# SBUF tiles placed on 32-byte instead of 64-byte boundaries in a two-block transformer kernel

## The edit

Sizes are rounded up to a multiple of 32 bytes instead of 64. The first address is still rounded to 64.

```diff
-LINE = 64
 CHUNK = 2048
...
-        base = [(nc.sbuf_base + LINE - 1) // LINE * LINE]
+        base = [(nc.sbuf_base + 63) // 64 * 64]
 
         def at(name, cols, dt=F32, offset=None, parts=P):
 
             if offset is None:
                 offset = base[0]
-                base[0] += (cols * 4 + LINE - 1) // LINE * LINE
+                base[0] += (cols * 4 + 31) // 32 * 32
...
         def u(name, cols, dt=F32, parts=P):
             o = here[0]
-            here[0] += (cols * 4 + LINE - 1) // LINE * LINE
+            here[0] += (cols * 4 + 31) // 32 * 32
```

## The program it belongs to

```python
def reference(...):
    x = first_block(x, ...)        # attention with T5 bias + RG-LRU, then conv-gated FFN
    return second_block(x, c, ...) # neighbourhood attention + SwiGLU, then MLA + MoE

def _moe(h, w_router, w_gu, w_down):          # h: 256 tokens x 1024
    probs = jax.nn.softmax((hf @ w_router).astype(jnp.float32), axis=-1)
    vals, idx = lax.top_k(probs, TOP_K)       # 2 of 8 experts
    wts = vals / jnp.sum(vals, axis=-1, keepdims=True)
    ...
    for e in range(N_EXPERTS):                # w_gu[e]: 1024 x 3584, w_down[e]: 1792 x 1024
        y = y + combine[:, e:e + 1] * _swiglu(hf, w_gu[e], w_down[e])
    return y.reshape(B, S, D)
```

## Where the time went without the edit

| | |
|---|---|
| median of 3 runs | 1275.03 us (1273.2 to 1277.62) |
| profiled execution, its own time | 1273.2 us |
| its span in the profile | 1271.0 us, 20171 instructions |
| mean granted TensorE clock | 0.996 of full speed |
| busy | PE 97%, PEld 86%, DVE 80%, ACT 62%, POOL 7% |
| chain that ended last | PE 68%, DVE 13%, DMA 5%, issue 4%, ACT 4% |
| DMA | 369.09 MB, mean 290 GB/s |

### Profiler output for the unedited kernel

How to read it: one execution, slowest core, us unless ns; L and a number is a source line. 1 busy time by engine, 2 the same in 40 slices (tenths; PEclk the granted TensorE clock), 3 DMA queues, 4 the chain that set the end, 5 groups by cost and what they waited for, 6 DMA issues and landing times.

```text
span 1271.0 us, 20171 instructions
## 1 busy us (share of the span) xinstructions
PE 1229.8 (97%) x7626; PEld 1095.1 (86%) x7626; DVE 1021.7 (80%) x1099; ACT 782.6 (62%) x997; POOL 92.5 (7%) x111
## 2 busy tenths in 40 slices
PE   6989999999999999999999999999999999999995
PEld 5978999987988799998888678898989898989884
DVE  6888799986765577776847569889898989898997
ACT  5775666544555454443436656777777777777774
POOL 0020000000572100000001302000000000000020
PEclk9999999999999999999999999999999999999998
DMA  9963897678954569988984139999999999999992
GB/s 310 340 236 104 300 323 264 225 283 262 250 164 166 170 215 329 308 299 335 352 267 160 48 116 379 397 392 366 390 353 394 356 406 347 407 346 406 345 410 95
DMA packets 163839, 369.09 MB, mean 290 GB/s; under 512 B 24405, under 2 KB 96416, under 8 KB 157368
## 3 DMA queue, kind: packets, MB, share of 16 engines
q1 hardware_dynamic: 157201, 350.72, 77.3%
q10 hardware_dynamic: 5094, 12.11, 2.7%
q0 software_dynamic: 1472, 5.28, 1.1%
HBM read 360.72 MB, written 14.70 MB: 295 GB/s over the span
## 4 chain that ended last, share of the span: by engine, by line
PE 68%; DVE 13%; DMA 5%; issue 4%; ACT 4%; SPq 3%; POOL 2%; ACTq 0%; DVEq 0%
PE ps L1308 19%; PE ps L774 7%; PE ps L776 7%; PE ps L775 7%; PE ps L1335 6%; PE ps L787 3%; PE ps L789 3%; PE ps L791 3%; DVE wlo L1893 3%; SPq L690 2%; PE ps L839 2%; PE ps L847 2%; DVE alo L1893 2%; DVE wlo L1886 2%; DVE acc_ends L1987 1%
## 5 line engine op out<-in xcount | busy, mean ns | idle before, releaser
L1373 ACT ACTIVATE whi<-raw 128x1024 fp32r<-128x1024 f32 x190 | 197.0, 1057 | 165.3 <-PE ps L776 109.1
L1886 DVE TENSOR_TENSOR wlo<-raw,whi 128x1024 fp32r<-128x1024 f32 x190 | 233.9, 1258 | 79.9 <-ACT whi L1373 77.0
L774 PE MATMUL ps<-ahi,whi 128*128 128x256 f32 x864 | 247.1, 286 | 2.9 <-DVE alo L1918 2.7
L776 PE MATMUL ps<-ahi,wlo 128*128 128x256 f32 x864 | 245.2, 284 | 0.0
L775 PE MATMUL ps<-alo,whi 128*128 128x256 f32 x864 | 245.1, 284 | 0.0
L1893 DVE TENSOR_TENSOR wlo<-raw,whi 128x1792 fp32r<-128x1792 f32 (+1 forms) x96 | 199.3, 2089 | 22.7 <-ACT whi L1386 22.3
L1386 ACT ACTIVATE whi<-raw 128x1792 fp32r<-128x1792 f32 (+1 forms) x96 | 167.1, 1755 | 53.7 <-PE ps L1308 25.2
L774 PEld LDWEIGHTS ps<-ahi,whi 128*128 128x128 f32 x864 | 166.6, 193 | 4.4 <-issue 3.9
L775 PEld LDWEIGHTS ps<-alo,whi 128*128 128x128 f32 x864 | 166.5, 193 | 0.7 <-issue 0.7
L776 PEld LDWEIGHTS ps<-ahi,wlo 128*128 128x128 f32 x864 | 166.5, 193 | 0.0
L1308 PE MATMUL ps<-whi,hchi 128*128 128x448 f32 x352 | 102.6, 373 | 1.9 <-DVEq L2494 1.2
(11 more groups left out here) (351 smaller groups left out, 2399.3 us busy)
## 6 DMA issues: line engine op xcount, KB each, us to landing
raw<-in_moe_w_gu SPq DMA_DIRECT2D x96, 896.0 KB, 6.9
ada<-in_w_ada SPq DMA_DIRECT2D x48, 1024.0 KB, 7.1
raw<-in_moe_w_down SPq DMA_DIRECT2D x32, 1024.0 KB, 7.8
ada<-in_moe_w_gu SPq DMA_DIRECT2D x32, 896.0 KB, 7.2
raw<-in_w_up SPq DMA_DIRECT2D x22, 1024.0 KB, 6.2
raw<-in_ffn_w_gu SPq DMA_DIRECT2D x22, 1024.0 KB, 8.9
ada<-in_moe_w_down SPq DMA_DIRECT2D x16, 1024.0 KB, 9.0
raw<-in_na_w_qkv SPq DMA_DIRECT2D x12, 1024.0 KB, 8.5
```

The costliest lines, as they stand in the source:

```text
L774: pe.matmul(o, h[:, k, cols], bhi[:, k], start=(k == 0), stop=False)
L776: m = pe.matmul(o, l[:, k, cols], bhi[:, k], start=False, stop=(k == KT - 1))
L1373: act.activation(high_, src, ACT.Copy).then_inc(hi_done, 1)
L1886: ve.tensor_tensor(low_, src, high_.bitcast(F32), ALU.subtract).then_inc(lo_done, 1)
```

## A guess before measuring

The prediction took TensorE to bound the kernel (busy 475 of the experts' 490 us), with the DMA engines close behind. It summed 1275 us plus 0 for the moved tiles to 1275 us, range 1270 to 1281 us.

## Timing with the edit

The edit cost 0.6% of the run time.

The changed kernel takes 1283.76 us (median of 6 runs, 1280.98 to 1284.7) against 1275.2 us (6 runs, 1273.2 to 1277.77): the ratio is 1.006, 95% interval 1.0046 to 1.0074. It is slower by about 8.6 us between the medians; the interval of the ratio allows 5.9 to 9.4 us. Its profiled execution has a span of 1280.1 us, against 1271.0. So the two traces stand 9.1 us apart. No instruction, byte or packet of weight data came or went (20171 instructions, 369.09 MB).

A forecast was written before the change was run, and what follows sets the result against it.

The forecast's parts named there:

- That the change adds no instruction, byte or wait: Whole kernel: nothing is added or removed; `small`, `mod` and the shared region's tiles only move by 32 bytes or slightly more.
- the moving side of the experts' matmuls, the weights' DMA and the splits keep their addresses: Weight tiles and `ahi`, `alo` stay put, so what carries most of the time reads and writes the same addresses.
- loads are hidden behind matmuls: Experts: stationary loads of 188 to 190 ns overlap matmuls of 373 ns, so some ns more per load stay hidden.
- the 373 ns set beside the load: Experts: duration of the matmul beside a stationary load, taken as room to hide the load's 188 ns.
- a start off 64 bytes has no price on VectorE: Convolution taps at `cv`, 4 and 8 bytes past a multiple of 64, take 476 ns; no price hinted, no aligned twin.
- The strongest way to slower: Stationary loads or moved operands fetch 9 pieces for 8; 55 us more load time, a quarter showing: about 1289 us.
- The sum of 1275 us: Whole kernel: 1275 us plus 0, range 1270 to 1281; chances 0.05 faster, 0.83 no change, 0.12 slower.

## Review

### Why the prediction was wrong

The cause, as the runs showed it: TensorE starts its matmuls of 512 columns further apart when their stationary and their moving tile are out of step, that is, when their distance in SBUF is 32 bytes (in either direction), 64 or 128 bytes off a multiple of 256. In step means a distance that is such a multiple; no other distances were tried. Before the change the shared region with the stationary activations lay at such a multiple from the weight tiles, only because the paddings of `vecs` and `cst` happened to add up to it (1344 + 3648 + 1024 + 128 = 6144 bytes from `vecs` to the region, and every tile ahead of them is a multiple of 4096). Padding `cst` to 3616 instead of 3648 bytes put the region 32 bytes out of step. The starts of successive matmuls then went from 226.9 to 233.4 ns apart in the down projections (480 of them) and from 228.5 to 233.2 in the experts' (672), and from 203.0 to 204.5 at 448 columns (1536): 3.1 + 3.2 + 2.3 = 8.6 us, against 8.6 us measured between the medians (5.9 to 9.4 by the interval). That this distance is the cause and not an alignment is shown by moving tiles, each time against the kernel before: only the six stationary tiles of the down projections and the experts (`ghi`, `glo`, `hchi`, `hclo`, `gchi`, `gclo`) off by 32 bytes cost 4.8 us; the changed kernel with only those put back was 1.4 us slower; the whole layout off by 32 bytes cost nothing (1276.0 against 1275.8 us); with all of it off by 32 bytes except those six tiles, the kernel took 1281.9 against 1275.8 us; the six tiles on a multiple of 64 bytes, but 64 bytes further on, cost 3.6 us; 128 bytes cost 4.5 us; 256 bytes cost nothing (1274.9 against 1276.2 us). Other engines' work on the tiles is not the cause: beside idle VectorE, ScalarE and GpSimd the down projections' matmuls went from 227.0 to 233.3 ns too.

Point by point:

- **That the change adds no instruction, byte or wait.** Right: 20171 instructions and 369.09 MB in both.
- **That the moving side of the experts' matmuls, the weights' DMA and the splits keep their addresses, and so their times.** The addresses did; the matmuls' times did not. This is the step that failed: it priced each operand by its own address, and so had no term for the matmuls in its sum (1275 us plus 0). What the runs showed in its place is a price on the distance between the two operands, about 6.4 ns for each matmul of a down projection, though its weights had stayed where they were. The Trainium skill, in the page "TensorE: Matmul & The Clock Gate", section "Step-by-step: what each phase is for", says that TensorE reads SBUF through two independent read ports, one for the streaming operand and one for the weight loads, so that loading the next tile's weights takes no read bandwidth from the running matmul. These runs do not bear out that the two are independent at every pair of addresses: moving one operand alone changed the spacing by 6.4 ns, moving both alike changed nothing.
- **That loads are hidden behind matmuls, so that a few ns more per load would not show.** The load did not grow at all (188 ns in both), so the question never arose. The room was read too large, though: the 373 ns set beside the load is the duration of a pipelined matmul, while such matmuls start 203.0 ns apart, 15 ns more than a load lasts. The loss sits in the matmuls' spacing, 226.9 to 233.4 ns, and since PE was already the bound in these stages (477.7 of 481.3 us busy in the experts') it came through to the end.
- **That a start off 64 bytes has no price on VectorE, argued from the convolution's taps.** The whole layout off by 32 bytes cost nothing measurable (ratio 0.9991 to 1.0015), so no engine of this kernel paid a price for a start off 64 bytes that reached the time. The step held, but it was not where the cost lay. The Trainium skill's page "SBUF — State Buffer", section "Operand start alignment", asks for a start at a multiple of the element size and adds that this is "about legality, not speed"; every tile here starts at such a multiple, and the whole layout 32 bytes off at an unchanged time agrees with it.
- **The strongest way to slower: a ninth 64-byte piece per stationary load, 55 us of load time, 1289 us.** The direction was the one that came and the mechanism was not: stationary tiles off 64 bytes were free as long as the weights were off with them, and stationary tiles on 64 bytes paid when they were 64 or 128 bytes out of step. A distance between two tiles was not among the rivals.
- **The sum of 1275 us, with a range to 1281 and 0.12 for slower.** The median came at 1283.8. The range was the spread of the runs and held next to nothing for a mechanism that touches over 2600 matmuls on the bounding engine, of which 3 ns each are 8 us.

What stays open: that 8.6 us by count meets 8.6 us between the medians is in part chance. With only the six tiles off, less came out than their spacings give by count (4.8 us against 7.7; 3.6 against 5.4 at 64 bytes; 4.5 against 7.1 at 128 bytes). The traces show where the two part. From first to last start the two down projections grew by 1.3 and 1.6 us in the changed kernel and in each run with only those tiles 32 or 64 bytes off, by 1.2 and 1.5 at 128 bytes, and by 0.0 wherever the tiles were in step. The experts' stage grew by 5.5 us in the changed kernel, but by 3.8, 1.3 and 2.7 us in those three runs, and by 2.8 us in the trace with the tiles 256 bytes on, where the kernel as a whole lost nothing. So single traces of that stage differ by more than part of the effect, and how much of its 5.5 us is the spacing is not settled to better than that. The other moved tiles hold 1.4 us (0.1 to 2.6) whose place is not known; 4.8 and 1.4 make 6.2 us, which lies at the low end of the interval of the change (5.9 to 9.4 us). Why TensorE's pace depends on this distance, and why at 256 columns being out of step saves time, was not tested, nor were distances other than those named.

### What to carry to other kernels

Where TensorE is the bound, look at the addresses of the two operands of a matmul together and not only one by one: note their distance modulo 256 bytes, and pad the tiles between them so that it is the same after a change. Padding that looks like waste may be what holds it, so a change of a small tile early in a layout has to be read for everything behind it. Before calling a layout change neutral, compare the spacing of successive matmul starts of one group in both traces; a tile that moved and one that stayed, on the same line (here 396 against 389 ns), show it at once.

### What the runs showed of the hardware

- Successive float32r matmuls of 512 columns, each with a weight load of 128 columns, start 226.9 ns apart in the down projections when the distance of their two operands is a multiple of 256 bytes (in step) and 233.0 to 233.4 ns when it is 32 bytes off such a multiple in either direction, or 64 or 128 bytes, at a granted clock of 1.00 (2.4 GHz) in the stretches.
- At 448 columns the spacing is 203.0 to 203.4 ns in step, 204.0 to 204.5 at 32 bytes, 202.4 at 64 and 204.0 at 128; with 256 columns it is 120.0 ns in step and 117.6 at 32 bytes, so the in-step layout is not the best one for every length.
- Where both operands had moved alike, the spacing of 512-column matmuls came back to 226.8 ns only after up to eight of them (four groups of 12 in the changed kernel).
- A start 32 bytes off a multiple of 64 for every tile at once changed neither the time (1276.0 against 1275.8 us) nor the 512-column matmuls (389 ns).
- The chip's float32 transposes of 128 columns, `ge` and `hrow` against the identity in `cst`, kept their 109 ns from start to start when `ge` and `hrow` moved by 32 bytes and `cst` did not.
